# First adaptive modulation on TensorE from regrouped weights, in four blocks, with the first gate and up tiles taken piece by piece

**Profiler page.** One profiled execution on the slowest core, in us unless ns is written; L12 is line 12 of the kernel. 1 busy time (PEld: TensorE's weight loads), 2 busy tenths in 40 slices (PEclk: granted clock), 3 DMA queues, 4 the chain that ended last, 5 costly groups with the idle time before them and its releaser, 6 DMA issues.

```text
span 2309.9 us, 38375 instructions
## 1 busy us (share of the span) xinstructions
PE 2243.6 (97%) x14760; PEld 2008.2 (87%) x14760; DVE 1632.7 (71%) x2331; ACT 1234.1 (53%) x1729; POOL 76.5 (3%) x143
## 2 busy tenths in 40 slices
PE   3999999999999999999999999999999999999999
PEld 2888998988888888999988889899888898898888
DVE  7888777678778888677685567666756676667655
ACT  4444567564446446585554465656544555565443
POOL 0100000000000000000000000000000000000000
PEclk9999999999999999999999999999999999999999
DMA  8887464547666785655555545434555464344552
GB/s 323 293 289 269 169 228 162 201 159 280 253 239 219 283 287 187 221 188 201 196 208 189 191 157 209 140 126 176 186 194 182 150 238 143 133 165 176 192 187 104
DMA packets 79509, 467.32 MB, mean 202 GB/s; under 512 B 10080, under 2 KB 10800, under 8 KB 33168
## 3 DMA queue, kind: packets, MB, share of 16 engines
q1 hardware_dynamic: 58480, 389.12, 46.9%
q0 software_dynamic: 19312, 71.74, 8.7%
q10 hardware_dynamic: 1584, 4.62, 0.5%
HBM read 458.56 MB, written 1.05 MB: 199 GB/s over the span
## 4 chain that ended last, share of the span: by engine, by line
PE 87%; ACT 4%; DVE 4%; issue 1%; DMA 1%; ACTq 1%; DVEq 1%
PE ps L811 21%; PE ps L526 17%; PE ps L528 16%; PE ps L527 16%; PE ps L813 10%; PE ps L640 2%; DVE wlo L1716 1%; DMA adat<-in_ada 1%; PE ps L654 1%; PE ps L687 1%; ACT merged L1270 1%; DVE hx L1820 1%; ACT whi L1156 1%; PE ps L606 0%; PE ps L596 0%
## 5 line engine op out<-in xcount | busy, mean ns | idle before, releaser
L1716 DVE TENSOR_TENSOR wlo<-raw,whi 128x2048 fp32r<-128x2048 f32 x360 | 823.8, 2291 | 212.8 <-ACT whi L1156 199.5
L1156 ACT ACTIVATE whi<-raw 128x2048 fp32r<-128x2048 f32 x359 | 686.2, 1912 | 224.4 <-PE ps L528 215.3
L811 PE MATMUL ps<-hx,whi 128*128 128x512 f32 x2112 | 750.5, 399 | 5.5 <-DVE hx L1820 3.7
L813 PE MATMUL ps<-hx,wlo 128*128 128x256 f32 x2112 | 593.7, 281 | 0.0
L811 PEld LDWEIGHTS ps<-hx,whi 128*128 128x128 f32 x2112 | 397.7, 188 | 105.8 <-issue 4.7
L526 PE MATMUL ps<-hx,whi 128*128 128x256 f32 (+1 forms) x1424 | 410.9, 289 | 1.1 <-DVE wlo L1716 1.0
L528 PE MATMUL ps<-hx,wlo 128*128 128x256 f32 (+1 forms) x1424 | 402.6, 283 | 0.0
L527 PE MATMUL ps<-hx,whi 128*128 128x256 f32 (+1 forms) x1424 | 402.6, 283 | 0.0
L813 PEld LDWEIGHTS ps<-hx,wlo 128*128 128x128 f32 x2112 | 399.8, 189 | 2.1
L526 PEld LDWEIGHTS ps<-hx,whi 128*128 128x128 f32 (+1 forms) x1424 | 272.1, 191 | 7.7 <-issue 4.8
L527 PEld LDWEIGHTS ps<-hx,whi 128*128 128x128 f32 (+1 forms) x1424 | 272.4, 191 | 0.2
(11 more groups left out here) (276 smaller groups left out, 2945.4 us busy)
## 6 DMA issues: line engine op xcount, KB each, us to landing
raw<-in_w SPq DMA_DIRECT2D x360, 1024.0 KB, 4.9
adat<-in_ada POOLq DMA_DIRECT2D x128, 512.0 KB, 4.7
raw<-in_ada SPq DMA_DIRECT2D x4, 512.0 KB, 8.3
blk<-in_block POOLq DMA_DIRECT2D x2, 926.5 KB, 6.3
set_a<-set_b SPq DMA_DIRECT2D x24, 64.0 KB
x<-in_x POOLq DMA_DIRECT2D x1, 1024.0 KB, 10.2
raw<-in_ada ACTq DMA_DIRECT2D x2, 512.0 KB, 14.4
set_b<-in_ada SPq DMA_DIRECT2D x2, 512.0 KB, 12.6
```

Of the source, the lines that this page charges most:

```text
L811: mm(ps[:, bank + i, :].rearrange("p (a s) -> p a s", a=2), whi[:, slot, col:col + P], hx[:, :, k, :], start=(k == 0), stop=False)
L813: last = mm(ps[:, bank + i, 0:S], wlo[:, slot, col:col + P], hhi[:, k, :], start=False, stop=(k == KD - 1))
L1156: A(whi[:, slot, :], raw[:, slot, :], ACT.Copy).then_inc(*T.counts("hi_ready"))
L1716: tt(wlo[:, slot, :], raw[:, slot, :], whi[:, slot, :].bitcast(F32), ALU.subtract)\
```

**Starting point.**

| | before |
|---|---|
| time, median of 3 runs | 2311.15 us (2310.94 to 2312.78) |
| the profiled execution's own time | 2311.5 us |
| its span in the trace | 2309.9 us |
| PE busy | 2243.6 us (97%) |
| DVE busy | 1632.7 us (71%) |
| ACT busy | 1234.1 us (53%) |
| chain that ended last | PE 87%, ACT 4%, DVE 4%, issue 1%, DMA 1% |

**Computes.**

```python
def modulate(x, g_pre, shift, scale):
    return rms_norm(x, g_pre) * (1 + scale) + shift

c_act = jax.nn.silu(c)                                    # 1 x 1024
for l in range(DEPTH):
    mod = (c_act @ ada_w[l] + ada_b[l]).reshape(bsz, 3, 3, 1024)[:, :, :, None, :]
    h = modulate(x, norm_pre[l, 0], mod[:, 0, 0], mod[:, 0, 1])
    x = residual_add(x, swiglu(h, ffn_w_gate[l, 0], ffn_w_up[l, 0], ffn_w_down[l, 0]), ...)
    ...
```

**Patch.** The 16 pieces are laid out anew by the host: pieces 4b to 4b + 3 hold, for block b, the weights from all 1,024 inputs to 512 outputs, namely two groups of 128 of the shift and the same two of the scale; each piece has 256 of the inputs, 128 on the partitions at a time. TensorE makes each block with eight float32 matmuls of 128 x 512 into one PSUM bank, with a column of silu(c) broadcast as the stationary side (`first_units`), so every partition holds the same 512 sums. VectorE takes the diagonal of each 128 x 128 part with the identity matrix (`first_block`) and makes the block's shift and scale. Blocks 0 and 1 come ahead of `turn_rows`; blocks 2 and 3 stand between the matmuls of the first gate and up tiles, which take h two of its eight parts at a time (`first_gate_up`). The pieces have other buffers, the `raw` ring is free of them, and the order of the loads in the two queues is another. The sine of the position tables moves from ahead of the rows' normalisation to behind the first pair of parts.

```diff
-        first_ada = [raw[:, 1 + i // 2, (i % 2) * D:(i % 2 + 1) * D] for i in range(4)]
-        first_ada += [t.rearrange("p a s -> p (a s)") for t in
-                      (set_b[:, 0:4, :], set_b[:, 4:8, :], set_b[:, 8:12, :], set_a[:, 16:20, :],
-                       merged[:, 0:4, :], merged[:, 4:8, :], ff[:, :, :])]
-        first_ada += [adat[:, 0, :], adat[:, 1, :]]
-        first_ada += [first_ada[2], first_ada[3], first_ada[4]]
+        first_ada = [t.rearrange("p a s -> p (a s)") for t in
+                     (merged[:, 0:4, :], merged[:, 4:8, :], set_b[:, 0:4, :], set_b[:, 4:8, :], set_b[:, 8:12, :],
+                      ff[:, :, :], set_a[:, 16:20, :])]
+        first_ada += [adat[:, 0, :], adat[:, 1, :], tables[:, :, :].rearrange("p a s -> p (a s)"), blk[:, 0:D]]
+        first_ada += first_ada[2:7]
...
         def _(sp):
+
+            def first(i):
+                sp.dma_start(first_ada[i], ada[i]).then_inc(s_first[i], 16)
+
+            first(0)
+            first(2)
             sp.dma_start(cact[:, :], cin.partition_broadcast(P)).then_inc(s_c, 16)
-            for i in (0, 3):
-                sp.dma_start(first_ada[i], ada[i]).then_inc(s_first[i], 16)
             sp.dma_start(raw[:, 0, :], w[0]).then_inc(sems["raw_full0"], 16)
-            for i in (6, 9, 12):
-                sp.dma_start(first_ada[i], ada[i]).then_inc(s_first[i], 16)
-            for i in (13, 14, 15):
-                sp.wait_ge(sems["first_used"], i - 10)
-                sp.dma_start(first_ada[i], ada[i]).then_inc(s_first[i], 16)
-            for j, used in ((1, 2), (2, 15)):
-                sp.wait_ge(sems["first_used"], used)
-                sp.dma_start(raw[:, j, :], w[j]).then_inc(sems[f"raw_full{j}"], 16)
+            first(5)
+            sp.dma_start(raw[:, 1, :], w[1]).then_inc(sems["raw_full1"], 16)
+            for i in (11, 12, 13, 14, 15):
+                sp.wait_ge(sems["first_used"], i - 8)
+                first(i)
+            sp.dma_start(raw[:, 2, :], w[2]).then_inc(sems["raw_full2"], 16)
...
-            def ffn(gate=None):
-                gate_up()
+            def first_units(b):
+
+                bank = 2 + b % 2
+                if b >= 2:
+                    pe.wait_ge(sems["first_mods"], b - 1)
+                for q in range(4):
+                    i = 4 * b + q
+                    pe.wait_ge(s_first[i], 16)
+                    for j in range(2):
+                        at = CONSTS["ccol"][0] + 2 * q + j
+                        last = mm(ps[:, bank, :], const[:, at:at + 1].broadcast_to([P, P]), first_ada[i][:, j * 512:(j + 1) * 512],
+                                  start=(q == 0 and j == 0), stop=(q == 3 and j == 1))
+                    last.then_inc(sems["first_used"], 1)
+
+            def pieces_wide(bank, slot, pieces):
+
+                for k in pieces:
+                    for i in range(2):
+                        col = k * 256 + i * P
+                        mm(ps[:, bank + i, :].rearrange("p (a s) -> p a s", a=2), whi[:, slot, col:col + P],
+                           hx[:, :, k, :], start=(k == 0), stop=False)
+                        last = mm(ps[:, bank + i, 0:S], wlo[:, slot, col:col + P], hhi[:, k, :],
+                                  start=False, stop=(k == KD - 1))
+                return last
+
+            def first_gate_up():
+                T.n["g_chunks"] += 1
+                a = tile()
+                pe.wait_ge(*T.next("h_ready", 2))
+                pieces_wide(4, a, (0, 1))
+                first_units(2)
+                pe.wait_ge(*T.next("h_ready", 2))
+                pieces_wide(4, a, (2, 3))
+                b = tile()
+                pieces_wide(6, b, (0, 1, 2, 3))
+                first_units(3)
+                pe.wait_ge(*T.next("h_ready", 2))
+                pieces_wide(4, a, (4, 5))
+                pieces_wide(6, b, (4, 5))
+                pe.wait_ge(*T.next("h_ready", 2))
+                pieces_wide(4, a, (6, 7)).then_inc(*T.counts("tile_used"))
+                pieces_wide(6, b, (6, 7)).then_inc(*T.counts("tile_used"))
+                fresh_h[0] = False
+
+            def ffn(gate=None, begin=gate_up):
+                begin()
...
 
             pe.wait_ge(s_const, 16)
             pe.wait_ge(s_idle, 1)
+            pe.wait_ge(sems["c_ready"], 1)
+            first_units(0)
+            first_units(1)
             turn_rows()
             for layer in range(DEPTH):
                 with T.layer(LAYER1):
                     fresh_h[0] = True
-                    ffn(0)
+                    ffn(0, first_gate_up if layer == 0 else gate_up)
...
-            def sublayer_begin(gain, shift=None, new_gain=True):
-                if new_gain:
-                    act.wait_ge(*T.next("mods_ready"))
-                for m in range(KD):
+            def pair_begin(gain, shift, b):
+                for m in (2 * b, 2 * b + 1):
                     if m % 2 == 0:
                         act.wait_ge(*T.next("tr_ready"))
                     src = ps[:, H_BANK[m // 2], m % 2 * S:(m % 2 + 1) * S]
@@ -1269,6 +1315,12 @@
                         else:
                             last = A(dst[:, m, :], src, ACT.Identity, scale=gain[:, m:m + 1], bias=shift[:, m:m + 1])
                     last.then_inc(*T.counts("t2_ready"))
...
+            def sublayer_begin(gain, shift=None, new_gain=True):
+                if new_gain:
+                    act.wait_ge(*T.next("mods_ready"))
+                for b in range(4):
+                    pair_begin(gain, shift, b)
...
-            for i in (1, 2, 4, 5, 7, 8, 10, 11):
+            for i in (1, 3, 4, 6, 7, 8, 9, 10):
                 act.dma_start(first_ada[i], ada[i]).then_inc(s_first[i], 16)
             act.wait_ge(s_pos, 32)
+            A(c("ccol"), c("ccol"), ACT.Silu).then_inc(*T.counts("c_ready"))
             act.wait_ge(s_c, 16)
             A(cact[:, :], cact[:, :], ACT.Silu).then_inc(*T.counts("c_ready"))
-            act.wait_ge(*T.next("ang_ready"))
-            A(tables2[:, :, :], tables2[:, :, :], ACT.Sin).then_inc(*T.counts("tab_ready"))
             use_ln_exp()
             unit_rows(((0, 0), (1, 0), (0, 1)))
             split_high()
...
+            def first_begin():
+                act.wait_ge(*T.next("mods_ready"))
+                for b in range(4):
+                    act.wait_ge(sems["first_mods"], b + 1)
+                    pair_begin(modf[:, 0, 8:16], modf[:, 0, 0:8], b)
+                    if b == 0:
+                        act.wait_ge(sems["ang_ready"], 1)
+                        A(tables2[:, :, :], tables2[:, :, :], ACT.Sin).then_inc(sems["tab_ready"], 1)
+                        use_ln_exp()
+                    elif b == 1:
+                        act.wait_ge(sems["raw_full1"], 16)
+                        A(whi[:, 1, :], raw[:, 1, :], ACT.Copy).then_inc(sems["hi_ready"], 1)
             for layer in range(DEPTH):
                 with T.layer(LAYER1):
-                    sublayer_begin(modf[:, 0, 8:16], modf[:, 0, 0:8])
                     if layer == 0:
-                        act.wait_ge(sems["raw_full1"], 16)
-                        A(whi[:, 1, :], raw[:, 1, :], ACT.Copy).then_inc(sems["hi_ready"], 1)
+                        first_begin()
+                    else:
+                        sublayer_begin(modf[:, 0, 8:16], modf[:, 0, 0:8])
...
-            def sublayer_begin():
-                for m in range(KD):
+            def first_block(b):
+
+                v.drain()
+                v.wait_ge(sems["first_used"], 4 * b + 4)
+                bank = 2 + b % 2
+                products = bufA[:, :, :].rearrange("p a s -> p (a s)")
+                for j in range(4):
+                    at = 2 * b + 8 * (j // 2) + j % 2
+                    nc.vector.tensor_tensor_reduce(products[:, j * P:(j + 1) * P], ps[:, bank, j * P:(j + 1) * P], ident, 1.0, 0.0,
+                                                   ALU.mult, ALU.add, modc[:, 0, at:at + 1])
+                v.drain()
+                for at in (2 * b, 8 + 2 * b):
+                    tt(modf[:, 0, at:at + 2], modc[:, 0, at:at + 2], p1(0, "ada_b", at, 2), ALU.add)
+                v.drain()
+                stt(out=modf[:, 0, at:at + 2], in0=modf[:, 0, at:at + 2], scalar=1.0, in1=p1(0, "norm_pre", 2 * b, 2),
+                    op0=ALU.add, op1=ALU.mult).then_inc(sems["first_mods"], 1)
+
+            def parts(pieces):
+                for m in pieces:
                     v.wait_ge(*T.next("t2_ready"))
...
-            v.wait_ge(*T.next("c_ready"))
-            for i in range(16):
-                v.wait_ge(s_first[i], 16)
-                nc.vector.tensor_tensor_reduce(first_ada[i], first_ada[i], cact[:, :], 1.0, 0.0, ALU.mult, ALU.add,
-                                               modc[:, 0, i:i + 1]).then_inc(*T.counts("first_used"))
-                if i == 3:
-                    v.wait_ge(s_x, 16)
-                    for j in range(3):
```

(39 more changed lines are left out.)

**Outcome.** The kernel needs nearly the same time, 0.25% more.

The changed kernel takes 2317.71 us (median of 15 runs, 2316.16 to 2318.13) against 2311.84 us for the kernel before (15 runs beside it): a ratio of 1.0025, 95% interval 1.0018 to 1.0032. It is slower by 5.9 us, 0.25%.

What follows compares the result with a forecast made beforehand. VectorE was taken to bound the start; from h at 32 us, tiles 11.3, blocks 6.9 and half rate 1 to 2 gave 52, chain and split 55.3 instead of 57.4: about 2 us gained, 2309.0 us (2305.6 to 2312.0).

Steps and rivals of the forecast that it cites:

- the price: New float32 matmuls on TensorE: 0.43 us per matmul of 512 columns, 13.8 us for all 32, at full rate.
- the 1 to 2 us of half rate: TensorE from the first parts of h at 32 us: some 1 to 2 us lost to half rate before 52.
- the gain of about 2 us that was forecast: Second pair of gate and up tiles: begins near 55.3 us instead of 57.4, leaving about 2 us.
- That the start of the second pair moves the end: Second gate and up tiles: whatever moves their start, 57.42 us before, moves the program's end by as much.
- That VectorE was the bound before and is freed: Program start: VectorE's reductions bound it, not the DMA; the change takes 16 of 1.23 us off VectorE.
- The start of the first tiles: Block 1's last piece lands at 26 us; matmuls end near 27.7, transposes near 31.4, first h near 32.
- The chain behind the last block: Behind block 3: diagonal about 2 us, scale and shift 2.3, split 0.4; 1 to 2 uncovered, third tile's split another 1 to 2.
- The rival that the forecast named: TensorE at half rate through blocks 2 and 3, 6.9 us more, VectorE's late splits never made up: 2315 us; no own chance.
- the forecast sum: Start of the program: the terms added up to a second pair beginning near 55.3 us and a time of 2309.0 us.

**Why the prediction was wrong.**

**The main cause.** The 32 new float32 matmuls take 0.86 us each on TensorE at its full rate, 27.5 us in all: two of them work off one piece of the weights, and the pieces begin 1.72 us apart. (TensorE's busy time rose by 27.7 us. That it is so near is chance: the first pieces ran at half rate, about 3 us more, while the transposes and the first tiles, which had run at half rate before, no longer did, about 3.5 us less.) Half of the new matmuls, those of the modulation's blocks 2 and 3, stand between the matmuls of the first gate and up tiles, and there nothing hides them. From the first matmul of these tiles to the start of the second gate and up tiles (the second pair) took 13.5 us before and 27.95 us after. The 14.4 us more are 13.8 us of new matmuls and 2.5 us of two new waits, less about 1.8 us that the kernel before lost at half rate: its first six steps of these tiles stood 0.64 us apart, its later ones, and nearly all of the changed kernel's, 0.35. The kernel before:

```profile
46.60 0.63 PE L811 MATMUL ps<-hx,whi 128*128 128x512 f32 x1
47.24 0.63 PE L811 MATMUL ps<-hx,whi 128*128 128x512 f32 x1
...
48.27 0.39 PE L811 MATMUL ps<-hx,whi 128*128 128x512 f32 x1
48.62 0.40 PE L811 MATMUL ps<-hx,whi 128*128 128x512 f32 x1
```

The earlier start of the first tiles, 34.05 instead of 43.90 us, gives back only 9.85 of the 14.4. With every second matmul left out the second pair began at 54.04 us instead of 62.00 and the kernel took 2308.9 us instead of 2317.7, below the kernel before (2311.25 us beside it).

**The step that failed** is the price: the forecast read a row of the kernel before, 0.43 us from start to start for "x2" float32 matmuls of 256 columns, as two matmuls, and got 0.43 us for one of 512 columns and 13.8 us for 32. The row was one matmul, which the chip runs as two instructions; the program runs that line 16 times, and the trace counts 32. The term was half of what it is. The second pair of tiles was forecast for 55.3 us and began at 62.0. Of the 6.7 us between, 6.9 us are the later two blocks, priced too low, and 2 us the later start of the first tiles; about 2 us went the other way, because the 1 to 2 us of half rate that the forecast kept for the first tiles did not come and the two waits behind the last block took 2.5 us where the sum had kept about 3.3. The mispriced term is larger than the gain of about 2 us that was forecast, and turned it into a loss. The Trainium skill, page "FP8 and Floating Point Precision", section "TensorE Precision Notes", says that true FP32 goes through the array in four passes. The trace agrees: 0.86 us against 0.23 us, start to start, for the 512-column matmuls of rounded operands in the same kernel, 3.7 times.

**That the start of the second pair moves the end** held, to within 1 to 2 us: it came 4.6 us later, and the profiled execution's span is 5.2 us longer. The 4.6 us are still there unchanged in the first layer's stick-breaking sums (a part of the program's attention), which begin at 345.7 us instead of 341.1. The last of these sums begin at 1,053.8 us instead of 1,048.9, 4.9 us later: TensorE's waits ahead of them grew from 4.3 to 4.6 us in all. Another 0.3 us comes by 1,353 us, and no run tells where. The three other runs (half of the new matmuls, a fifth of their work, or the last block not waited for) lost more behind the second pair, 0.8 to 1.8 us of the profiled span, and their traces show a place: behind a wait of 1.8 us in the same sums TensorE's clock fell to half for a short stretch. The kernel before and the changed kernel have the same wait without the fall, so the wait alone does not decide it. First the kernel before, then the run with every second matmul left out:

```profile
388.00:391.00 3.00, 1.17 (x9) 0.92 (x8) 1.97 (x4) 1.29 (x2) 0.00 (x0) 1.00 0.85 314
388.00:391.00 3.00, 3.00 (x17) 3.00 (x16) 2.27 (x1) 2.92 (x3) 0.00 (x0) 0.53 0.27 63
```

The third number from the end is the granted clock, 1.00 and 0.53.

**That VectorE was the bound before and is freed** held: 16 reductions of 1.22 us went and 16 diagonals of 0.29 us came, its work fell by 13.1 us in all, and the first tiles began 9.85 us earlier.

**The start of the first tiles**, forecast as last piece at 26, matmuls to 27.7, transposes to 31.4, first h at 32, came 2 us late, at 34.05: TensorE was still at its matmuls, which ended at 30.4 without a wait for the last three pieces. Two other misses work against each other: the 16 transposes took 1.91 us where 3.7 were forecast, because TensorE ran at full rate by then, and 1.7 us instead of 0.6 passed from them to the first h. With every second matmul left out the new matmuls ended at 28.3, and the first tiles began at 31.92. The forecast had called the earlier transposes half rate by setting them beside the misread price. Half rate it was, as the 1.91 us show, but that the comparison gave it was luck: a float32 matmul of 128 columns takes 0.22 us from start to start at full rate, a transpose of as many 0.12.

**The chain behind the last block** was sized right: 1 to 2 us uncovered ahead of the last parts of h and 1 to 2 us behind the third tile's split were forecast; the trace has 1.21 and 1.27 us. (The second of these waits is for a sum on VectorE that takes the gate tile out of PSUM and stands right behind that split.) With the last block not waited for, both went, and the time fell by 3.2 us to 2314.5, still above the kernel before.

**The rival that the forecast named**, TensorE at half rate through the later blocks for 6.9 us more and 2315 us, had nearly the right sum by a wrong way. The later blocks ran at full rate, 1.72 us a piece. Only the first pieces, up to about 19 us, ran at half (the first piece's row is 3.78 us long where later ones are 1.88), where pieces were still being waited for.

With the price halved, that is with every second matmul left out, the rest of the forecast sum comes out: second pair forecast at 55.3 us and measured at 54.04, time forecast at 2309.0 us and measured at 2308.9. That the times agree to 0.1 us is luck: the second pair came 1.3 us earlier than forecast, 3.4 us ahead of the kernel before, and only 2.3 us of that arrived at the end.

**What to carry to other kernels.**

Before a row with a count is used as a price, count how often the program runs that line: where the trace has twice as many, the row's "x2" is one operation. When work moves from a slower engine to TensorE, put its whole price against the time that TensorE idles there; here 13.8 us of matmuls, put between matmuls already back to back, made that stretch 14.4 us longer. And a work reduction stops paying at the next bound: with half of the new matmuls left out the kernel took 2308.9 us instead of 2317.7, and with about a fifth of their work left 2309.0, no less.

**What the runs showed of the hardware.**

- A float32 matmul of 128x128 by 512 columns is two instructions in the trace, 0.43 us each at full rate and twice that at half (with every second matmul left out, the row of two such matmuls was 3.62 us long at 18.77 us and 1.88 us long at 42.10); a float32 transpose of 128 columns is one, 16 of them in 1.91 us at full rate.
- TensorE's pace halved although the column of the granted clock reads 1.00: the 16 transposes took 1.91 us in the changed kernel, right behind a row of matmuls, and 3.38 us where TensorE had mostly waited for pieces (a run with about a fifth of the new matmuls' work), a ratio near that of its two levels, 2.4 and 1.2 GHz. Less work ahead made the following work slower. The Trainium skill, page "TensorE: Matmul & The Clock Gate", section "What's actually happening", says that the clock is set by how busy TensorE has been; these two rows agree.
- The 1.00 there is no reading. The trace's own record of the clock begins only where the rows become faster, at 18.97 us in the changed kernel, 32.24 in the run with a fifth and 47.96 in the kernel before, and ahead of its first record the column shows 1.00. Later it does read: 0.53 from 388 to 391 us in the run with every second matmul left out, where matmuls of 256 columns stood 0.21 us apart instead of 0.12.
